# Additions of an expert around the low part, a first projection slot tile by tile, and a norm row between the tiles of x

## What was changed

In the experts, `add_result` is taken in two parts. The addition of the first scatter result comes ahead of the low part of the next chunk and the low part of a slot, the other three after them; bank 4 becomes the first scatter bank and bank 7 the last. Before the next item's down product PE waits for the first addition only, and for all four ahead of `turn_hot`, which writes bank 7. At the head of a layer ACT and DVE take the split of the first slot after the transposed tile 0 and the second after tile 1, and PE starts tile 0 of the first slot once tile 0 is split. At the start of the kernel the first norm row is loaded by SyncE between the two tiles of x, slot 3 no longer waits for the parameters, and POOL issues the parameter loads only when slot 1 has landed.

```diff
@@ -71,7 +71,7 @@
 CLOSE_SLOTS = ITEM_SLOTS - OPEN_SLOTS
 MAX_OVER = 3
 ITEMS = EXPERTS + MAX_OVER
-SCATTER_BANKS = (7, 0, 1, 4)
+SCATTER_BANKS = (4, 0, 1, 7)
 MARGIN_AT = 4
 LANDING = 16
 
@@ -284,7 +284,7 @@
             return low[:, r, :] if r < RAW else more_low[:, r - RAW, :]
 
         sems("high_ready", "slot_split", "slot_used", "tile0_done")
-        sems("x0_loaded", "x1_loaded", "gain_loaded", "param_loaded", "router_loaded")
+        sems("x0_loaded", "x1_loaded", "first_gain_loaded", "gain_loaded", "param_loaded", "router_loaded")
         sems("const_made", "const_chain", "dist_made", "masked", "ident_r_made", "router_high", "router_split", "qkg_scaled")
         sems("x_squared", "x_ms", "x_rs", "hn_ready", "turned", "turned_high", "turned_ready", "x_updated")
         sems("piece_ready", "piece_turned", "piece_high", "piece_split")
@@ -313,15 +313,13 @@
 
             def send(j, to, src):
 
-                if j == LEAD:
-
-                    sp.wait_ge(s["param_loaded"], 7 * LANDING)
                 if last_there(j) is not None:
                     sp.wait_ge(s["slot_used"], last_there(j) + 1)
                 sp.dma_start(to(j), src).then_inc(landed[raw_place(j)], LANDING)
 
-            for t in range(TILES):
-                sp.dma_start(xr[:, t, :], x[t * P:(t + 1) * P, :]).then_inc(s[f"x{t}_loaded"], LANDING)
+            sp.dma_start(xr[:, 0, :], x[0:P, :]).then_inc(s["x0_loaded"], LANDING)
+            sp.dma_start(gain[:, :], g_mix[0].partition_broadcast(P)).then_inc(s["first_gain_loaded"], LANDING)
+            sp.dma_start(xr[:, 1, :], x[P:2 * P, :]).then_inc(s["x1_loaded"], LANDING)
             for l in range(LAYERS):
                 for c in range(IN_SLOTS):
                     send(BASE_IN[l] + c, eight, narrow(w_in[l])[:, :, c * NARROW:(c + 1) * NARROW])
@@ -398,7 +396,7 @@
             send_item(extra + (EXPERTS - 1), expert_of(extra), None)
 
             for q in range(2):
-                sp.wait_ge(s["m_added"], (extra + (EXPERTS - 1)) * 4 + (2 * q + 3))
+                sp.wait_ge(s["m_added"], (extra + (EXPERTS - 1)) * 4 + (2 * q + 6))
                 cut = slice(512 * q, 512 * q + 512)
                 sp.dma_start(out.rearrange("(t p) n -> p t n", p=P)[:, :, cut], xr[:, :, cut]).then_inc(s["x_stored"], LANDING)
             sp.wait_ge(s["x_stored"], TILES * LANDING)
@@ -426,7 +424,6 @@
                 nc.gpsimd.memset(wsT[CHUNK:P, :, 0:CHUNK], 0.0).then_inc(s["masked"], 1)
                 pool.wait_ge(s["masked"], 3 * (l + 1))
 
-            load_gain(0)
             nc.gpsimd.memset(halves, -0.5).then_inc(s["const_made"], 1)
             nc.gpsimd.memset(ident[:, :], 0.0).then_inc(s["const_chain"], 1)
             pool.wait_ge(s["const_chain"], 1)
@@ -441,6 +438,7 @@
             nc.gpsimd.iota(dist[:, P:SCORES], [[-1, 2 * P]], base=P, channel_multiplier=1,
                            allow_small_or_imprecise_dtypes=True).then_inc(s["const_made"], 1)
             nc.gpsimd.memset(ones[:, :], 1.0).then_inc(s["const_made"], 1)
+            pool.wait_ge(landed[raw_place(1)], LANDING)
             load_params(0)
             pool.dma_start(wr[:, :], w_router).then_inc(s["router_loaded"], LANDING)
             chain = [0]
@@ -586,6 +584,7 @@
                     if l > 0:
                         square_rows(2 * l, lambda t: act.wait_ge(s["x_updated"], 2 * OUT_SLOTS + 2 * (t + 1)), (t,))
                     turn_high(t, [(q, 8 * l + 2 * t + q) for q in range(2)])
+                    high_to(base + t)
                 high_to(base + LEAD - 1)
                 def exps(n):
 
@@ -850,7 +849,10 @@
 
             def weighed_rows(l, tiles=range(TILES)):
 
-                dve.wait_ge(s["gain_loaded"], LANDING * (3 * l + 1))
+                if l == 0:
+                    dve.wait_ge(s["first_gain_loaded"], LANDING)
+                else:
+                    dve.wait_ge(s["gain_loaded"], LANDING * (3 * l))
                 for t in tiles:
                     if l == 0:
                         dve.wait_ge(s[f"x{t}_loaded"], LANDING)
@@ -868,8 +870,8 @@
                                             th[cut].bitcast(F32), ALU.subtract).then_inc(s["turned_ready"], 1)
 
             dve.sem_inc(s["evac_d"], IN_BANKS)
-            for name in ("m_part_ready", "m_added"):
-                dve.sem_inc(s[name], 1)
+            dve.sem_inc(s["m_part_ready"], 1)
+            dve.sem_inc(s["m_added"], 4)
             dve.wait_ge(s["const_made"], 7)
 
             link("dist_made", nc.vector.scalar_tensor_tensor(dist[:, :], dist[:, :], -1.0, dist[:, :], ALU.mult, ALU.max))
@@ -886,6 +888,7 @@
                     weighed_rows(l)
                 for t in range(TILES):
                     turn_low(t, [(q, 8 * l + 2 * t + q) for q in range(2)])
+                    low_to(base + t)
                 low_to(base + LEAD - 1)
 
                 def scale_a():
@@ -971,7 +974,7 @@
                 def norm_groups(groups, done):
 
                     dve.wait_ge(s["group_rs"], 2 * l + done)
-                    dve.wait_ge(s["gain_loaded"], LANDING * (3 * l + 2))
+                    dve.wait_ge(s["gain_loaded"], LANDING * (3 * l + 1))
                     for t in range(TILES):
                         for g in groups:
                             to, col, width = OUT_GROUPS[g]
@@ -1094,7 +1097,7 @@
                         nc.vector.tensor_tensor(xr[:, t, cut], xr[:, t, cut], ps[:, 4 + 2 * (c % 2) + t, 0:NARROW], ALU.add)\
                             .then_inc(s["x_updated"], 1)
 
-                    dve.wait_ge(s["gain_loaded"], LANDING * (3 * l + 3))
+                    dve.wait_ge(s["gain_loaded"], LANDING * (3 * l + 2))
                     dve.wait_ge(s["x_updated"], 12 * l + TILES * (c + 1))
                     nc.vector.tensor_tensor(hn[:, :, cut], xr[:, :, cut], gain[:, cut].unsqueeze(1).broadcast_to([P, TILES, NARROW]),
                                             ALU.mult).then_inc(s["piece_ready"], 1)
@@ -1240,9 +1243,9 @@
                                                 res_h[:, 512 * q:512 * q + 512].bitcast(F32), ALU.subtract)\
                             .then_inc(s["m_res_ready"], 1)
 
-                def add_result():
-
-                    for n, (q, t) in enumerate(((0, 0), (0, 1), (1, 0), (1, 1))):
+                def add_result(first, end):
+
+                    for n, (q, t) in tuple(enumerate(((0, 0), (0, 1), (1, 0), (1, 1))))[first:end]:
                         dve.wait_ge(s["m_scattered"], i * 4 + (n + 1))
                         v = xr[:, t, 512 * q:512 * q + 512]
                         nc.vector.scalar_tensor_tensor(v, ps[:, SCATTER_BANKS[n], :], item_gate[:, t, bass.ds(i, 1)], v,
@@ -1272,14 +1275,15 @@
                     if u == step_slots(EX_CHUNKS)[2][1] and not last:
                         result_low()
                     if u == ITEM_SLOTS + 1:
+                        add_result(0, 1)
                         part_low(EX_CHUNKS + 1)
                     if not last or u + SPLIT < CLOSE_SLOTS:
                         low_item(u + SPLIT)
                     if u == ITEM_SLOTS + 1:
-                        add_result()
+                        add_result(1, 4)
                 if last:
                     result_low()
-                    add_result()
+                    add_result(0, 4)
 
             for u in range(2):
                 j = BASE_MOE + u + SPLIT
@@ -1322,12 +1326,14 @@
                                                 ident[:, :])
                     m.then_inc(s["turned"], 1)
 
-            def project(j, places, free=None, counts=None, x=(th, tl), part=(0, KD)):
+            def project(j, places, free=None, counts=None, x=(th, tl), part=(0, KD), second=None):
 
 
                 for t in range(TILES):
                     if counts:
                         pe.wait_ge(s[free], counts[t])
+                    if second is not None and t == 1:
+                        pe.wait_ge(s["turned_ready"], second)
                     for k in range(*part):
                         rows = slice(t * P, (t + 1) * P)
                         m = three(places[t], x[0][:, k, rows], x[1][:, k, rows], eight(high_at, j)[:, k, :], eight(low_at, j)[:, k, :],
@@ -1340,7 +1346,7 @@
                 base, after = BASE_IN[l], BASE_OUT[l]
                 for t in range(TILES):
                     turn(t, HN_STEPS * l + t + 1)
-                pe.wait_ge(s["turned_ready"], 8 * l + 4)
+                pe.wait_ge(s["turned_ready"], 8 * l + 2)
 
                 def turn_pairs(pairs, bank):
 
@@ -1400,7 +1406,8 @@
 
                     pe.wait_ge(s["evac_a"], IN_SLOTS * l + c + 1)
                     pe.wait_ge(s["evac_d"], IN_SLOTS * l + c + 1)
-                    project(base + c, [ps[:, 2 * (c % IN_BANKS) + t, 0:NARROW] for t in range(TILES)])
+                    project(base + c, [ps[:, 2 * (c % IN_BANKS) + t, 0:NARROW] for t in range(TILES)],
+                            second=8 * l + 4 if c == 0 else None)
                     if c == 3:
```

(2 more changed lines are left out.)

## The program it belongs to

```python
def reference(x, ...):
    for l in range(2):
        h = rms_norm(x, g_mix[l])
        proj = h @ w_in[l]                       # 1024 x 2304
        mix = mixers(proj)                       # 256 x 1024, each group normed with g_out
        x = x + mix @ w_out[l]
        h = rms_norm(x, g_ffn[l])
        if l == 0:
            x = x + (silu(h @ w_gate_d) * (h @ w_up_d)) @ w_down_d       # 2816 wide
        else:                                    # top 2 of 8 experts, 3584 wide
            for e in range(8):
                x = x + combine[:, e:e + 1] * ((silu(h @ wg[e]) * (h @ wu[e])) @ wd[e])
    return x
```

## Baseline

| what | value |
|---|---|
| median of 3 runs (lowest, highest) | 1499.38 us (1498.26, 1499.98) |
| the profiled execution, its time | 1494.55 us |
| the profiled execution, its span | 1492.4 us |
| PE busy (share of the span) | 1425.7 us (96%) |
| DVE busy | 1138.1 us (76%) |
| ACT busy | 937.1 us (63%) |
| POOL busy | 93.0 us (6%) |
| moved by DMA, mean rate | 423.64 MB, 284 GB/s |

### One profiled run, no edit

How to read it: one execution, slowest core, us unless ns; L and a number is a source line. 1 busy time by engine, 2 the same in 40 slices (tenths; PEclk the granted TensorE clock), 3 DMA queues, 4 the chain that set the end, 5 groups by cost and what they waited for, 6 DMA issues and landing times.

```text
span 1492.4 us, 20365 instructions
## 1 busy us (share of the span) xinstructions
PE 1425.7 (96%) x7586; PEld 1208.2 (81%) x7586; DVE 1138.1 (76%) x932; ACT 937.1 (63%) x839; POOL 93.0 (6%) x138
## 2 busy tenths in 40 slices
PE   5989999989987999999999999999999999998998
PEld 5979999979886888788878878878887887887886
DVE  5675644455767988888888798888888888888785
ACT  4454533345546777677767677767776776776673
POOL 3121000001105600000000000000000000000000
PEclk9999999999998999999999999999999999999999
DMA  9616555554333998989999899999989999899893
GB/s 331 196 56 216 181 186 172 194 171 156 113 100 127 385 364 312 386 312 342 352 338 366 315 355 365 339 365 332 367 321 348 368 327 378 325 345 353 300 361 133
DMA packets 204262, 423.64 MB, mean 284 GB/s; under 512 B 6816, under 2 KB 55968, under 8 KB 203952
## 3 DMA queue, kind: packets, MB, share of 16 engines
q1 hardware_dynamic: 202480, 416.31, 77.0%
q0 software_dynamic: 1728, 6.60, 1.4%
HBM read 421.84 MB, written 1.05 MB: 283 GB/s over the span
## 4 chain that ended last, share of the span: by engine, by line
PE 83%; DVE 6%; issue 4%; DMA 4%; ACT 3%; DVEq 0%; SPq 0%; ACTq 0%; POOLq 0%
PE ps L1311 26%; PE ps L1313 26%; PE ps L1312 26%; DMA raw<-in_w_down_e 3%; PE ps L1592 1%; DVE low L1218 1%; PE ps L1558 1%; ACT high L783 1%; DVE xr L1248 1%; ACT work L593 1%; DVE res_l L1239 1%; PE ps L1321 0%; PE ps L1568 0%; DMA gain<-in_g_mix 0%; PE ps L1372 0%
## 5 line engine op out<-in xcount | busy, mean ns | idle before, releaser
L1218 DVE TENSOR_TENSOR low<-raw,high 128x2048 fp32r<-128x2048 f32 x309 | 703.7, 2290 | 139.3 <-ACT high L783 138.1
L783 ACT ACTIVATE high<-raw 128x2048 fp32r<-128x2048 f32 x310 | 594.9, 1919 | 206.5 <-PE ps L1313 153.9
L1311 PE MATMUL ps<-high,item_h 128*128 128x512 f32 x904 | 361.7, 400 | 5.7 <-DVE more_low L1218 4.3
L1313 PE MATMUL ps<-high,item_l 128*128 128x512 f32 x904 | 357.9, 396 | 0.0
L1312 PE MATMUL ps<-low,item_h 128*128 128x512 f32 x840 | 332.4, 396 | 0.0
L1311 PE MATMUL ps<-high,part_h 128*128 128x512 f32 x528 | 210.5, 399 | 10.7 <-DVE xr L1248 9.9
L1313 PE MATMUL ps<-high,part_l 128*128 128x512 f32 x528 | 209.2, 396 | 0.0
L1312 PE MATMUL ps<-low,part_h 128*128 128x512 f32 x528 | 209.0, 396 | 0.0
L1311 PEld LDWEIGHTS ps<-high,item_h 128*128 128x128 f32 x904 | 171.0, 189 | 44.4 <-DVE more_low L1218 4.7
L1313 PEld LDWEIGHTS ps<-high,item_l 128*128 128x128 f32 x904 | 170.6, 189 | 40.4
L1312 PEld LDWEIGHTS ps<-low,item_h 128*128 128x128 f32 x840 | 158.9, 189 | 36.0
(11 more groups left out here) (211 smaller groups left out, 1449.5 us busy)
## 6 DMA issues: line engine op xcount, KB each, us to landing
raw<-in_w_down_e SPq DMA_DIRECT2D x112, 1024.0 KB, 5.1
raw<-in_w_gate_e SPq DMA_DIRECT2D x104, 1024.0 KB, 5.1
raw<-in_w_up_e SPq DMA_DIRECT2D x104, 1024.0 KB, 5.1
raw<-in_w_in SPq DMA_DIRECT2D x18, 1024.0 KB, 8.1
raw<-in_w_gate_d SPq DMA_DIRECT2D x11, 1024.0 KB, 5.2
raw<-in_w_up_d SPq DMA_DIRECT2D x11, 1024.0 KB, 5.1
raw<-in_w_down_d SPq DMA_DIRECT2D x11, 1024.0 KB, 4.9
raw<-in_w_out SPq DMA_DIRECT2D x8, 1024.0 KB, 4.9
```

Source lines behind the costliest of these rows:

```text
L783: nc.scalar.activation(high[:, split_place(j), :], raw_at(j), ACT.Copy)\
L1218: nc.vector.tensor_tensor(low_at(j), raw_at(j), high[:, split_place(j), :].bitcast(F32), ALU.subtract)\
L1311: nc.tensor.matmul(out_, xh, wh, start=start, stop=False)
L1313: return nc.tensor.matmul(out_, xl, wh, start=False, stop=stop)
```

## Measured

Faster: a run takes 1.1% less time than it did.

| what | before | after |
|---|---|---|
| median (lowest to highest) | 1499.68 us (1498.26 to 1505.07, 4 runs) | 1484.09 us (1481.85 to 1485.88, 4 runs) |
| the profiled execution, its time | 1494.55 us | 1485.88 us |
| the profiled execution, its span | 1492.4 us | 1484.1 us |
| granted TensorE clock over the span | 0.989 | 0.982 |
| PE busy (share of the span) | 1425.7 us (96%) | 1434.9 us (97%) |

The change makes the kernel faster: the ratio is 0.9889 with an interval of 0.986 to 0.9917. The medians differ by 15.6 us, the two profiled executions by only 8.7 us. The instruction count of PE is the same (7586), and yet it is busy for 9.2 us longer: the two profiles were granted different clocks.

The account below looks back on a forecast made before the run. TensorE, busy 96% of the span, was taken to bound the kernel. Gains of 9 us (expert boundaries), 5 us (start) and 1 us (second layer) sum to 15 us, giving 1484.5 us, range 1480 to 1491 us.

Parts of the forecast that it names:

- this term: Boundaries between experts: PE's six waits for the additions into x, 9.9 us in all, of which 9 us would be gained.
- the early addition: Expert boundary: one addition of about 0.7 us comes first and releases the down product before PE reaches it.
- The start: Kernel start: slot 0 lands at 10 to 11 us, PE starts at 14.5 to 16 us; 5 us gained.
- The second layer: Head of the second layer: tile 0 alone gates PE's start, which brings about 1 us more.
- The parameters: Late parameter loads: land near 27 us and cost nothing, as POOL stands idle 19.3 us before the heads' first norm.
- The strongest way to the other side: Parameters land after 45 us, stalling PE's first projection; experts then wait for slots: 1505 us; chance of slower 0.03.
- the shift of the start reaches the end: Whole kernel: the start's gain lasts to the end because the slot ring waits for PE, not PE for loads.

## Review

### Why the prediction was right

**The main cause.** Most of the gain is PE's wait at the boundary between two experts. Before, PE stood 9.9 us in six waits for all four additions of a result into x, although only the one that reads bank 4 stood in its way; it came last of the four. With bank 4 taken first and PE waiting for that one addition, the waits were gone: with the experts' part of the change alone the kernel took 1486.78 us against 1498.94 us, 12.2 us less, and the stretch from the first to the last scatter matmul shrank from 877.7 us to 864.8 us (866.2 us after the whole change). The forecast for this term, 9 us of the 9.9 us, was right in kind and 2.5 us low against the 11.5 us of the whole change's trace: a wait listed with 1.38 us held PE up for about 1.65 us, which makes about 11.6 us of the 9.9 us. The mechanism was told almost right: the prediction gave the early addition as what releases PE. With that addition left behind the low parts, and only the banks' order and PE's counts changed, the time was the same, 1486.56 us, because the first addition then ends at about 872.4 us and PE arrives at 872.93 us. The rows before had shown it: 0.74 us behind a start of 871.71 us is ahead of 873.1 us.

**The start.** It was forecast that slot 0 lands at 10 to 11 us and PE starts at 14.5 to 16 us; it was 10.9 and 15.23 us. The 5 us stand in the trace as 5.2 us. With only the loads changed PE started at 16.29 us. Reading the landing from the bytes that stand ahead of it worked, with some luck in the sizes: 4.5 and 2.6 MB at 320 GB/s were taken, while the mean rates up to the two landings, 301 GB/s over 16.13 us and 275 GB/s over 10.9 us, give about 4.9 and 3.0 MB. Both were 0.4 MB low, and their difference was right.

**The second layer.** About 1 us was forecast. PE begins the projection 4.7 us after the last matmul of the layer before (330.24 to 334.92 us), against 6.2 us before (329.96 to 336.11 us): 1.5 us.

**The parameters.** They were expected to land near 27 us and cost nothing. POOL waited 2.6 us for them, masked them and still waited 6.1 us for its next input. A side of it was not foreseen: POOL, held until slot 1 had landed, made the factor for the rows of x 9.8 us later, and ACT waited 2.9 us for it; PE did not wait. The strongest way to the other side, parameters behind slots 2 to 7 and loads that limit the experts, did not come: PE shows no new wait in either place.

**The sum.** 9 + 5 + 1 = 15 us gave 1484.5 us; the median is 1484.09 us. The total came closer than its terms deserve. By the traces they are 11.5, 5.2 and 1.5 us, 18.2 us; by the medians the kernel with only the experts' part of the change brought 12.2 us, and the one with only the loads and the order by tiles 3.5 us. So the experts were forecast 2.5 to 3 us too low and the head, by the medians, 2.5 us too high, and the errors cancel: that the total is off by 0.4 us only is partly luck. The two ratios multiplied, 0.9901 x 0.9968 = 0.9869, lie inside the interval of the whole (0.986 to 0.9917), so the parts add within what can be measured.

**What the prediction left out.** It said that the shift of the start reaches the end. In the two profiles it doesn't: the lead of 5.2 us is 1.4 us at 113 us, at the first scatter of an expert PE is 3.1 us behind the kernel before, and the 8.3 us of span are the 11.5 us of the experts less what the head lost. The step passed over is the clock. In the attention heads it falls to half for stretches, earlier and for longer in the profile after: 20 to 22 matmuls in 4 us from 88 to 100 us, where the kernel before had 28 to 30 at full clock. Part of this is the single profile and not the change: two kernels with the head unchanged fell to 0.79 from 80 to 112 us as well, and came to the experts 6.0 and 10.9 us later than the profile before. And the shift does get through where the clock stays up: with only the loads changed PE started 4.2 us earlier and was still 3.8 us ahead at the first scatter, at a mean clock of 0.991. Another part goes with the change. The loads together with the order by tiles gained 4.8 us by their ratio (2.2 to 7.3 us), where the trace's terms add to 6.7 us; at a like clock (0.984 to 0.986) they gained 6.2 us, 1499.0 against 1492.8 us. All four runs of the whole change were granted 0.979 to 0.983, and the 16 runs of the two kernels with the order by tiles 0.9825 in the mean, against 0.985 for the 43 runs of the four kernels without it. That the order by tiles lowers the clock, and pays back about as much as it gains, fits these numbers; it was not isolated, and why it should is open.

### What to carry to other kernels

When an engine waits for a count of several results, ask which of them it really needs: putting the one that frees the bank first, and waiting for that one alone, was worth 11.5 us over the boundaries of eight experts, with no work moved. Loads that nobody reads for 20 us shouldn't stand ahead of the first weights; the bytes ahead of a landing, at the rate seen in the trace, tell what moving them brings. And before two profiles are subtracted, their granted clocks should be compared: here they hid half of a gain that the medians show.

### What the runs showed of the hardware

The same program differs from run to run by the clock it is granted. The kernel before took 1494.40 us at a mean granted clock of 0.992 and 1506.59 us at 0.976, the two ends of 23 runs; between them that is 0.76 us for each thousandth, and a straight line through all 23 gives 0.54 us. The profile before, at 0.989 and 1494.55 us, was one of the fast ones, 5 us under its median, and the profile after, at 0.982, was 1.8 us over its own. That is why the pair shows 8.7 us and the medians 15.6 us. For its own kernel the clock of the profile after was nothing special: the four runs had 0.979 to 0.983. The Trainium skill, in "TensorE: Matmul & The Clock Gate", section "What's actually happening", says that a gate passes a share of a 2.4 GHz clock's pulses according to how busy the engine has recently been. The trace agrees in the two levels and in where the clock falls, in the attention heads where PE waits often.

A wait of PE can cost more than its length. At the first boundary before, where PE stood for 2.9 us, the clock fell in the stretches that follow (same columns as above):

```profile
615.00:619.00 4.00, 1.85 (x8) 1.14 (x7) 4.00 (x5) 3.25 (x2) 0.00 (x0) 1.00 1.04 417
619.00:623.00 4.00, 3.25 (x10) 2.63 (x11) 4.00 (x4) 0.10 (x1) 0.00 (x0) 0.76 1.03 394
623.00:627.00 4.00, 4.00 (x16) 3.17 (x15) 2.41 (x2) 1.92 (x1) 0.00 (x0) 0.82 1.05 383
```

At 0.76 and 0.82 over 4 us each, about 1.7 us of full clock is missing. With only the loads changed the wait at this boundary was 2.3 us, and the clock stayed at 1.00 from 615 to 627 us. At the start of the last item, where PE stood 4.5 us for a low part, the kernel after had a stretch of ten microseconds at 0.73:

```profile
1360.00:1370.00 10.00, 5.50 (x25) 4.20 (x25) 10.00 (x9) 5.88 (x5) 0.00 (x0) 0.93 1.05 407
1370.00:1380.00 10.00, 10.00 (x34) 7.91 (x33) 4.74 (x6) 3.83 (x2) 0.00 (x0) 0.73 0.77 266
```

Over the two stretches that is about 3.4 us of full clock, where the kernel before, behind a wait of 4.3 us at the same place, lost 1.7 us (0.94 and 0.89 in the stretches from 1370 and 1380 us). The difference is most of what the experts took longer after the whole change, 866.2 us in place of the 864.8 us with the experts' part alone, whose stretches there show 0.89 and 0.94.
